# Moving the sample rows to the end of a gather pipeline and interleaving output projections with it

## The edit

The order of tiles becomes 0, 1, 2, 3, samples. Tiles 0, 1 and 2 are projected ahead of the steps; the matmuls of tile 3 stand at every second step from 10 to 40, those of the samples at every second step from 50 to 64, with their residuals and norms after them. Only query block 0 of tile 0 is made before the first gather. As `wo` is needed until step 64, gathers 0 to 69 use six places, and the ring has ten from gather 70 on. The query weights are loaded in two parts, the first 512 columns first. Cut to its core:

```diff
-                sp.dma_start(K.wq[:, :, :], d["wq"]).then_inc(K.s_wq, 16)
-                sp.dma_start(K.x[:, 0:4, :], ...).then_inc(K.s_x, 16)
+                sp.dma_start(K.x[:, 0, :], d["x_tok"][0:P, :]).then_inc(K.s_small, 16)
+                sp.dma_start(K.wq[:, :, 0:512], d["wq"][:, :, 0:512]).then_inc(K.s_wq[0], 16)
+                sp.dma_start(K.x[:, 1:4, :], ...).then_inc(K.s_x, 16)
+                sp.dma_start(K.wq[:, :, 512:], d["wq"][:, :, 512:]).then_inc(K.s_wq[1], 16)
...
-        order = [4, 0, 1, 2, 3]
+        order = [0, 1, 2, 3, 4]
...
+        WIDE = 70
+        place = [n % RB if n < WIDE else (n - WIDE + RB) % R for n in range(NS)]
+        uses = [sum(p == place[n] for p in place[:n + 1]) for n in range(NS)]
+        before = [max((j for j in range(n) if place[j] == place[n]), default=-1) for n in range(NS)]
...
-        query = {(k, b): max(0, first[k] + QS * b - 36) for k in range(1, NT) for b in range(4)}
+        query = {(k, b): max(0, first[k] + QS * b - 36) for k in range(NT) for b in range(4 if k < NT - 1 else 1) if k or b}
...
-        RESIDUAL = (0, 3, 5)
+        PROJECT = {10 + 2 * m: (3, m) for m in range(2 * KD)}
+        PROJECT |= {50 + 2 * m: (4, m) for m in range(KD)}
+        RESIDUAL, NORM, SPREAD = {46: 3, 68: 4}, {47: 3, 69: 4}, {49: 3, 71: 4}
...
             def _(pool):
...
-                    if n == RB:
+                    if n == WIDE:
                         pool.wait_ge(s_om, NT)
-                    if n >= R:
-                        pool.wait_ge(s_mm, n - R + 1)
+                    if before[n] >= 0:
+                        pool.wait_ge(s_mm, before[n] + 1)
...
             def _(dve):
...
                 residual(0)
+                spread(0)
...
                 gates(0, 0)
                 residual(1)
-                dve.wait_ge(s_xs, 48)
+                residual(2)
+                spread(1)
+                spread(2)
...
             def _(act):
...
                 norm(1)
                 norm(2)
-                norm(3)
-                norm(4)
-                turned_out(1)
                 for n in range(NS):
                     k, s = steps[n]
+                    if n in NORM:
+                        norm(NORM[n])
...
             def _(pe):
...
-                project(1, 0)
-                turn(0)
-                sample_scores()
-                project(1, 1)
-                pe.wait_ge(s_h, 1)
-                project(2, 0)
-                project(2, 1)
-                pe.wait_ge(s_h, 2)
-                project(3, 0)
-                project(3, 1)
-                pe.wait_ge(s_sr, 1)
-                project(4, 0)
-                project(4, 1)
-                turn(1)
+                for m in range(2 * KD):
+                    project(0, m)
+                turn(0)
+                pe.wait_ge(K.s_wq[0], 16)
+                for c in range(KD):
+                    queries(0, 0, c)
+                turn_queries(0, 0)
+                scores(0, 0)
+                for m in range(2 * KD):
+                    project(1, m)
+                pe.wait_ge(s_h, 1)
+                for m in range(2 * KD):
+                    project(2, m)
+                pe.wait_ge(K.s_wq[1], 16)
...
                     for kb in due(n, SCORE):
                         scores(*kb)
+                    if n in PROJECT:
+                        if PROJECT[n][1] == 0:
+                            pe.wait_ge(s_h, (2, 4)[PROJECT[n][0] - 3])
+                        project(*PROJECT[n])
```

More of the change, by code:

```diff
@@ L1151, in _ @@
                 sp.dma_start(K.ident4[:, :], d["ident4"]).then_inc(K.s_small, 16)
-                sp.dma_start(K.wq[:, :, :], d["wq"]).then_inc(K.s_wq, 16)
-                sp.dma_start(K.x[:, 0:4, :], d["x_tok"][0:SEQ, :].rearrange("(i p) n -> p i n", p=P)).then_inc(K.s_x, 16)
+                sp.dma_start(K.x[:, 0, :], d["x_tok"][0:P, :]).then_inc(K.s_small, 16)
+                sp.dma_start(K.wq[:, :, 0:512], d["wq"][:, :, 0:512]).then_inc(K.s_wq[0], 16)
+                sp.dma_start(K.x[:, 1:4, :], d["x_tok"][P:SEQ, :].rearrange("(i p) n -> p i n", p=P)).then_inc(K.s_x, 16)
+                sp.dma_start(K.wq[:, :, 512:], d["wq"][:, :, 512:]).then_inc(K.s_wq[1], 16)
             @block.tensor
@@ L1239, in part @@
         def part(k, b):
-            return b if k == 0 else 1 + 4 * (k - 1) + b
+            return 4 * k + b
+        WIDE = 70
+        place = [n % RB if n < WIDE else (n - WIDE + RB) % R for n in range(NS)]
+        uses = [sum(p == place[n] for p in place[:n + 1]) for n in range(NS)]
+        before = [max((j for j in range(n) if place[j] == place[n]), default=-1) for n in range(NS)]
         def slot(n):
-            m = n % R
+            m = place[n]
             return UVb[:, m, :, :] if m < RB else UVa[:, m - RB, :, :]
@@ L1313, in due @@
             return [kb for kb, at in query.items() if at + behind == n]
-        out_banks = [acc[0][:, :, :], acc[1][:, :, :], acc[0][:, :, :], acc[1][:, :, :], psc[:, :, :]]
+        out_banks = [acc[0][:, :, :], acc[1][:, :, :], acc[0][:, :, :], acc[1][:, :, :], acc[1][:, :, :]]
         with S.block() as block:
@@ L1320, in _ @@
             def _(sp):
-                sp.wait_ge(s_xn, 1)
+                sp.wait_ge(s_xn, NT)
                 for q in range(1, 4):
@@ L1343, in _ @@
                                             bass.IndirectOffsetOnAxis(ap=expert[:, at, s % QS:s % QS + 1], axis=0))\
-                        .then_inc(s_uv[n % R], 16)
+                        .then_inc(s_uv[place[n]], 16)
             @block.vector
@@ L1354, in residual @@
                     dve.wait_ge(s_om, k + 1)
-                    dve.wait_ge(K.s_x if k else K.s_small, 16 if k else 80)
-                    if k:
+                    dve.wait_ge(K.s_x if 0 < k < NT - 1 else K.s_small, 16 if 0 < k < NT - 1 else 96)
+                    if i < 4:
                         ins = tt(K.x[:r, i, :], K.x[:r, i, :], out_banks[k].rearrange("p a b -> p (a b)"), ALU.add)
@@ L1361, in residual, with spread @@
                             c = K.x[0:NSMP, 4, q * D // 4:(q + 1) * D // 4]
-                            ins = tt(c, c, acc[0][q * NSMP:(q + 1) * NSMP, 0, 0:D // 4], ALU.add)
+                            ins = tt(c, c, acc[1][q * NSMP:(q + 1) * NSMP, 0, 0:D // 4], ALU.add)
                     ins.then_inc(s_h, 1)
+                def spread(k):
+                    i = order[k]
+                    r = ROWS[i]
                     dve.wait_ge(s_std, k + 1)
@@ L1469, in _ @@
                     if n in RESIDUAL:
-                        residual(2 + RESIDUAL.index(n))
+                        residual(RESIDUAL[n])
+                    if n in SPREAD:
+                        spread(SPREAD[n])
+                    if n == first[NT - 1]:
+                        dve.wait_ge(s_xs, 48)
                     for kb in due(n, BEST):
@@ L1480, in _ @@
                         result(k - 1)
-                    dve.wait_ge(s_uv[n % R], 16 * (n // R + 1))
+                    dve.wait_ge(s_uv[place[n]], 16 * uses[n])
                     u = slot(n)[:, 0, :]
@@ L1532, in _ @@
                 norm(2)
-                norm(3)
-                norm(4)
-                turned_out(1)
                 for n in range(NS):
                     k, s = steps[n]
-                    if 0 < k < NT - 1 and s == TURN_OUT:
+                    if n in NORM:
+                        norm(NORM[n])
+                    if k < NT - 1 and s == TURN_OUT:
                         turned_out(k + 1)
@@ L1555, in _ @@
                         act.wait_ge(s_mm, n - RD + 1)
-                    dst, src = (dg[:, n % RD, :], K.ident[:, :]) if k else (dg[:, n % RD, 0:NSMP], ident4[:, :])
+                    dst, src = (dg[:, n % RD, :], K.ident[:, :]) if k < NT - 1 else (dg[:, n % RD, 0:NSMP], ident4[:, :])
                     act.wait_ge(s_wt, n + 1)
@@ L1570, in turn @@
                     mm.then_inc(s_xt, 1)
[L1572 to L1592, removed]
                 def queries(k, b, c):
@@ L1600, in queries @@
                         pe.wait_ge(s_re, n)
-                    mm = pe.matmul(pq[:r, 0, :], xnT[:, c, 0:r], K.wq[:, c, 4 * b * P:4 * (b + 1) * P],
-                                   start=(c == 0), stop=(c == KD - 1))
+                    if k < NT - 1:
+                        mm = pe.matmul(pq[:, 0, :], xnT[:, c, :], K.wq[:, c, 4 * b * P:4 * (b + 1) * P],
+                                       start=(c == 0), stop=(c == KD - 1))
+                    else:
+                        for q in range(4):
+                            mm = pe.matmul(pq[q * NSMP:(q + 1) * NSMP, 0, :], xnT[:, c, 0:NSMP],
+                                           K.wq[:, c, 4 * q * P:4 * (q + 1) * P], start=(c == 0), stop=(c == KD - 1))
                     if c == KD - 1:
@@ L1606, in turn_queries @@
                 def turn_queries(k, b):
-                    r = ROWS[order[k]]
+                    r = held[k]
                     n = part(k, b)
```

(27 more changed lines are left out.)

## The computation

```python
def peer_ffn(xn, wq, k1, k2, u_tab, v_tab):          # tables of 16384 rows x 1024 f32
    q = (xc @ wq).reshape(c, PEER_HEADS, 2, PEER_HALF)
    s1 = jnp.einsum('chd,kd->chk', q[:, :, 0], k1, preferred_element_type=jnp.float32)
    s2 = jnp.einsum('chd,kd->chk', q[:, :, 1], k2, preferred_element_type=jnp.float32)
    v1, i1 = lax.top_k(s1, PEER_TOPK)
    v2, i2 = lax.top_k(s2, PEER_TOPK)
    ...
    sc, ci = lax.top_k(cand, PEER_TOPK)
    expert = ia * PEER_KEYS + ib
    gate = jax.nn.softmax(sc, axis=-1)
    a = jnp.einsum('chkd,cd->chk', u_tab[expert], xc, preferred_element_type=jnp.float32)
    wgt = (gate * jax.nn.gelu(a, approximate=False)).astype(xc.dtype)
    return jnp.einsum('chk,chkd->cd', wgt, v_tab[expert])

def hybrid_layer(...):
    ...
    x = x + mixed @ w_out
    x = x + peer_ffn(rms_norm(x, norm2_g), peer_wq, peer_k1, peer_k2, peer_u, peer_v)
```

## The kernel as it stood

| what | before |
| --- | --- |
| time, median of 3 | 1710.07 us (1709.98 to 1710.89) |
| time of the profiled execution | 1711.23 us |
| span of the profiled execution | 1709.4 us |
| busy: TensorE / VectorE / ScalarE / GpSimd | 85% / 60% / 40% / 40% |
| gather queue, share of 16 DMA engines | 81.3%, 573.37 MB |
| HBM traffic over the span | 362 GB/s |

### Profiler output for the unedited kernel

How to read it: one execution, slowest core, us unless ns; L and a number is a source line. 1 busy time by engine, 2 the same in 40 slices (tenths; PEclk the granted TensorE clock), 3 DMA queues, 4 the chain that set the end, 5 groups by cost and what they waited for, 6 DMA issues and landing times.

```text
span 1709.4 us, 15368 instructions
## 1 busy us (share of the span) xinstructions
PE 1457.1 (85%) x4529; PEld 645.5 (38%) x4529; DVE 1033.6 (60%) x2628; ACT 679.2 (40%) x1984; POOL 681.5 (40%) x751
## 2 busy tenths in 40 slices
PE   7877698999898989889888979797989797888887
PEld 3644474322343333333333334343333333333322
DVE  7445514447758485767666675747484757576654
ACT  3544531224344343434344343434343434343433
POOL 1384000235454443444444445353444444443531
PEclk9988889999898999899999999999999999999999
DMA  8318145599999999999999999999999999999996
GB/s 297 104 44 172 63 167 206 213 380 388 421 422 421 421 422 422 421 422 421 422 421 422 422 422 420 421 422 414 419 413 422 409 424 416 422 416 421 404 422 272
DMA packets 94772, 618.40 MB, mean 362 GB/s; under 512 B 11424, under 2 KB 17648, under 8 KB 24064
## 3 DMA queue, kind: packets, MB, share of 16 engines
q0 software_dynamic: 79184, 573.37, 81.3%
q1 hardware_dynamic: 15504, 44.05, 7.9%
HBM read 612.55 MB, written 5.69 MB: 362 GB/s over the span
## 4 chain that ended last, share of the span: by engine, by line
PE 36%; DMA 30%; DVE 16%; ACT 3%; issue 1%; SPq 0%; POOL 0%; ACTq 0%; POOLq 0%
PE sb_peer_acc L1681 27%; DMA sb_peer_UV<-peer_uv,sb_peer_expert 16%; DMA sb_kept_V<-peer_uv,sb_peer_expert 12%; PE sb_peer_pq L1601 4%; DVE sb_peer_UV L1483 4%; DVE sb_kept_V L1483 2%; PE sb_peer_acc L1620 2%; DMA sb_rows_wq<-wq 2%; ACT sb_peer_dg L1558 2%; DVE sb_peer_hot L1436 1%; DVE sb_peer_f L1439 1%; DVE sb_peer_idx L1379 1%; DVE sb_peer_idx L1387 1%; DVE sb_peer_left L1380 1%; PE sb_peer_psc L1620 1%
## 5 line engine op out<-in xcount | busy, mean ns | idle before, releaser
L1681 PE MATMUL sb_peer_acc<-sb_peer_UV,sb_peer_dg 128*128 128x512 f32 (+1 forms) x1312 | 648.1, 631 | 117.1 <-ACT sb_peer_dg L1558 116.1
L1342 POOL DMA_INDIRECT sb_peer_UV<-peer_uv,sb_peer_expert x328 | 362.6, 1106 | 606.3 <-PE sb_peer_acc L1681 442.3
L1483 DVE CUSTOM_DVE_ANT_0 sb_peer_UV<-sb_peer_UV,sb_rows_xn 128x1024 f32<-128x1024 f32 x328 | 397.6, 1225 | 273.4 <-DMA sb_peer_UV<-peer_uv,sb_peer_expert 272.7
L1681 PE MATMUL sb_peer_acc<-sb_kept_V,sb_peer_dg 128*128 128x512 f32 (+1 forms) x864 | 422.9, 626 | 71.4 <-ACT sb_peer_dg L1558 70.9
L1681 PEld LDWEIGHTS sb_peer_acc<-sb_peer_UV,sb_peer_dg 128*128 128x128 f32 (+1 forms) x1312 | 242.0, 194 | 490.8 <-issue 245.8
L1548 ACT ACTIVATE sb_peer_ga<-sb_peer_a 128x1 f32<-128x1 f32 x544 | 109.8, 202 | 697.6 <-DVE sb_peer_a L1483 687.0
L1342 POOL DMA_INDIRECT sb_kept_V<-peer_uv,sb_peer_expert x216 | 245.0, 1134 | 314.1 <-PE sb_peer_acc L1681 275.3
L1483 DVE CUSTOM_DVE_ANT_0 sb_kept_V<-sb_kept_V,sb_rows_xn 128x1024 f32<-128x1024 f32 x216 | 262.1, 1225 | 178.1 <-DMA sb_kept_V<-peer_uv,sb_peer_expert 177.9
L1681 PEld LDWEIGHTS sb_peer_acc<-sb_kept_V,sb_peer_dg 128*128 128x128 f32 (+1 forms) x864 | 159.8, 194 | 313.1 <-issue 162.5
L1558 ACT ACTIVATE sb_peer_dg<-sb_kept_ident,sb_peer_wt 128x128 f32<-128x128 f32 (+1 forms) x544 | 215.9, 397 | 72.8 <-PE sb_peer_acc L1681 24.7
L1552 ACT ACTIVATE sb_peer_wt<-sb_peer_ga,sb_peer_gate 128x1 f32<-128x1 f32 x544 | 160.2, 294 | 18.7
(11 more groups left out here) (257 smaller groups left out, 1011.0 us busy)
## 6 DMA issues: line engine op xcount, KB each, us to landing
sb_peer_UV<-peer_uv,sb_peer_expert POOLq DMA_INDIRECT x328, 19.5
sb_kept_V<-w_out SPq DMA_DIRECT2D x1, 4096.0 KB, 13.2
sb_kept_V<-peer_uv,sb_peer_expert POOLq DMA_INDIRECT x216, 19.5
sb_rows_wq<-w_in SPq DMA_DIRECT2D x1, 3072.0 KB, 19.3
sb_rows_wq<-xT SPq DMA_DIRECT2D x8, 272.0 KB, 7.1
sb_rows_wq<-w_in SPq DMA_DIRECT2D x8, 256.0 KB, 7.4
sb_rows_wq<-w_mem SPq DMA_DIRECT2D x1, 2048.0 KB, 8.1
sb_rows_wq<-kpad SPq DMA_DIRECT2D x8, 256.0 KB, 9.8
```

The costliest lines, as they stand in the source:

```text
L1342: pool.indirect_dma_start(slot(n).rearrange("p e c -> p (e c)"), None, d["peer_uv"], bass.IndirectOffsetOnAxis(ap=expert[:, at, s % QS:s % ...
L1483: dve.tensor_tensor_reduce(u, u, K.xn[:, order[k], :], 1.0, 0.0, ALU.mult, ALU.add, a[:, n % RW:n % RW + 1]).then_inc(s_dot, 1)
L1681: mm = pe.matmul(acc[k % 2][:r, c, :], dg[:, n % RD, 0:r], slot(n)[:, 1, c * 512:(c + 1) * 512], start=(s == 0), stop=(s == count[k] - 1))
```

## On the chip

Slower: a run takes 0.85% more time than it did.

The changed kernel takes 1725.03 us (median of 4 runs, 1722.73 to 1726.66) against 1710.15 us before (1709.98 to 1710.89): a ratio of 1.0085, 95% interval 1.0068 to 1.0103, so 14.9 us slower. The profiled execution after is its fastest run (1722.73 us), and the one before (1711.23 us) lies above its median, so the spans differ by less, 11.3 us.

A forecast was written before the change was run, and what follows sets the result against it. The prediction took the gathers to bound the kernel from 340 us on, at 422 GB/s. Gather 70 lands 8 to 12 us late and the last store returns 1 to 2 us: 1718 us, 1702 to 1729 in 8 of 10 cases.

The forecast's parts named there:

- the gathers bound the kernel: From 340 us on: the kernel is bound by its gathers, 2.49 us for each 1.05 MB at 422 GB/s.
- nothing is given back: From gather 70 on: both kernels run at the DMA's rate, so a lag of 8 to 12 us stays.
- The first gather was expected 8 us later: At the start: the first gather comes near 307 us instead of 299.
- tile 0's matmuls stand where the samples' took 3.66 us: Ahead of the first gather: all 32 matmuls of tile 0 take 14.3 us in place of the samples' 3.66 us.
- shorter query matmuls: Between tile 0's matmuls and the first gather: query matmuls take less time than before; no size given for them alone.
- The second burst: After the six landed gathers: gathers resume near 330 us, waiting only for tiles 1 and 2; gather 6 was issued at 333 before.
- 3 us ahead: After the start: net of later first gather and less idle time, the steps run some 3 us ahead of before.
- A pause shorter by 10 us: Behind the first six gathers: DMA idle time falls from about 17 to about 6 us.
- A loss of 7 us by gather 27: Up to gather 27: six places, with 4 us of slack against VectorE bursts of 5 and 6 us, lose about 7 us.
- A loss of 8 to 10 us at gathers 48 to 55: Around gathers 48 to 55: six places lose 8 to 10 us, with a norm and table changes near step 47.
- Gather 70 was to land 8 to 12 us later: At gather 70, after the losses under six places: it lands 8 to 12 us later than before.
- The gain at the end: At the last store: being smaller, samples only, it returns 1 to 2 us.

## Looking back

### Why the prediction was right, and where it was not

The forecast was 1718 us, slower, within 1702 to 1729; measured were 1725.03 us against 1710.15. The main cause is a start that wins too little, and a ring of six places that keeps it so. DMA time counts as missing here by a stretch's length times one minus its rate over 422 GB/s. The first gather comes 13.1 us later, the DMA time missing in the first burst of six gathers and the pause behind it shrinks by only 10.3 us, and then one block of steps, the second with a selection among them, near 440 to 482 us, misses 8.7 us of DMA time that was 0.1 us before. With ten places from gather 6 on, and otherwise the same order of work, the kernel took 1713.96 us, so the ring is worth 11 of the 15 us. With ten places and without the residual, norm and scaling of tile 3 it took 1710.55 us (ratio to before 0.9994 to 1.0020): leaving out these two brings back the time of before, though the first gather of that kernel still came 14.9 us later than before.

Point by point:

- That the gathers bound the kernel, and that from some 550 us on nothing is given back, was right: both kernels run at 421 to 422 GB/s in most of it, and the lag of 12.6 us at step 75 stays between 10.0 and 12.6 us and is 12.1 us at the last dot product. The Trainium skill ("DMA: Bandwidth & Descriptors", section "Where 436 GB/s comes from") puts the share of one core in the HBM at about 358 GB/s and calls a measured 425 GB/s near the rate of the fabric. The trace of this one-core kernel, 422 GB/s over hundreds of microseconds, agrees with the second figure and lies above the first.
- The first gather was expected 8 us later, near 307 us; it came at 312.28 us, 13.1 us later. That tile 0's matmuls stand where the samples' took 3.66 us was sized right (14.3 us expected, 13.97 measured). The step that failed is "shorter query matmuls": they took 9.99 us instead of 7.07. TensorE had idled 5.62 us for the norm and began them at a granted clock of 0.50 (1.2 GHz); before, its clock was 1.00 there. At 1.00 they would not have been shorter either: by an estimate from tile 0's 32 matmuls of the same shape, which took 13.97 us, 16 take 7.0 us.
- The second burst was expected near 330 us, 3 us ahead of before, as it would wait only for the projections of tiles 1 and 2. With six places gather 6 needs a place back from the first step, and that step waits for the residual of tile 2 and two norms as well: dot product 0 starts at 329.21 us, and gather 6 was issued at 335.30 us, 2.3 us behind (332.98). A pause shorter by 10 us is as forecast; its start was not.
- A loss of 7 us by gather 27 was expected from six places. The dot products led the kernel before by 9.2 us at step 24 and were 0.5 us behind at step 30, so that lead went, but it was one of the dot products and not of the DMA: gather 6 was issued 2.3 us and gather 27 1.2 us later than before, and the DMA time missing up to the second block, 5.2 us, is smaller than before the change (7.6 us).
- A loss of 8 to 10 us at gathers 48 to 55 was expected, and the second block misses 8.7 us. The size was right, the cause only in part: the loss was laid to six places that do not cover the bursts of such a block, a norm among them, but with ten places this block misses 8.9 us. Taking tile 3's residual, norm and scaling out lowers it to 5.1 us with six places and to 3.1 us with ten; taking nearly all interleaved projections out leaves 7.7 us. Counted with the stretch ahead of the block, which evens out the scatter of single executions, the norm is worth 2 to 4 us. So the norm amid a selection on VectorE and ScalarE costs more there than the ring, and a part remains without either.
- Six places do cost at a selection block with nothing interleaved among its steps: with six places until gather 134 the third and fourth block miss about 4 us more each, the fourth being free of such work, and the kernel took 1729.08 us. Their larger price in this kernel, though, is the pause (7.7 us with six places, 0.1 us with ten), which the prediction took as a given.
- Gather 70 was to land 8 to 12 us later than before: dot product 69 is 9.5 us later. The terms given for it, 3 us ahead and then losses of 7 and of 8 to 10 us, add up to 12 to 14 us and not to 8 to 12. Not forecast were 3.1 us more at steps 72 to 75, behind the samples' norm. The gain at the end was put at 1 to 2 us and was 0.8 us (lag of 12.1 us at the last dot product, 11.3 us at the end of the span).
- That the number came so near is in part luck. Counted by first gather and missing DMA time, the kernel stood 2.8 us behind at the end of the pause instead of 3 us ahead, and 0.4 us behind ahead of the second block, where the forecast's terms make it 4 us: one step missed to the bad side and the next to the good side.

What stays open: how the remaining 3.1 us of the second block divide between the selection itself and the interleaved matmuls, and what a first gather at its old time would have brought under this order; neither was tried alone. With ten places the selection of that block waited 10.56 us for TensorE's scores, and 10.59 us without the norm, against 2.23 us in the changed kernel and 5.44 before; the interleaved matmuls were left out only with six places, so that they cause this wait is not shown.

### What to carry to other kernels

When a kernel is bound by one queue, add up what that queue misses (length times one minus rate over full rate) stage by stage, from the first transfer on: here, over eight kernels, the differences of this sum from before give those of the spans within 1.5 us, while the busy share read 0.99 in a stretch whose rate was a tenth too low (382 of 422 GB/s). Two executions of the same work differed by up to 2.6 us in a stretch, so smaller differences between single traces say nothing. Work moved from a waiting stretch into a pipeline is free only if the buffer in front can cover it together with the burst that is already there; a norm with two table loads beside a selection was not covered here even by ten places. And before a ring is made narrower in order to start early, ask when its first place comes free again: a few full places that wait for one late consumer are a pause.

### What was not expected of the hardware

TensorE's granted clock fell to 0.50 within a wait of 5.62 us for the norm, and stood there from 280 to 290 us, in a chain on which everything waited; it was 0.92 in the next microsecond and 1.00 behind it. The query matmuls took 9.99 us, and 9.01 to 10.06 us in the six other profiled executions of kernels with the new order, against 7.07 before. In these seven executions, whose work up to the first gather is one and the same, the first gather came anywhere from 309.2 to 314.1 us; the last stage itself began its matmuls anywhere from 258.5 to 264.4 us, so most of the scatter comes in ahead of the last stage. The timed runs spread likewise: those of the changed kernel by 3.9 us, those of the kernel before by 0.9 us over four runs in the same comparison, but by 5.9 and 7.4 us over the 13 and 14 runs beside the other kernels.
